# A two-layer trunk: two experts' results spread by TensorE, earlier gathers, entry by tile, retention in pairs

## The edit

Retention takes two heads at a time: their score matmuls alternate, their sums are made transposed (v as the weights, the decayed scores moving) into the two halves of one bank, copied by ScalarE and turned back. Experts 30 and 31 are no longer stored to HBM: a matrix of gates (slot by token) is made for them, and TensorE multiplies it with their results, into the same banks in which it rebuilds x from its two parts. The gathers wait for the store of expert 29 only; their sum is added last. The norm, the transposes and the split of x at a layer's entry, and the last norm, run tile by tile; GpSimd makes three of the four rests of x. The first weights of layer 1 are loaded behind the last expert's. Where fewer lines are shown, "..." stands.

```diff
+    for p in range(N_PAIR):
+        for n in range(2):
+            for i in (2 * n, 2 * n + 1):
+                for a in range(2):
+                    job("rs", 2 * p + a, i, bank=2 * (i - 2 * n) + a, releases=2 if i < NT - 1 else 1)
+            if p and n == 0:
+                job("o", "ret", p - 1)
+            job("T", 8 + 2 * p + n)
+        job("sum", p)
+    job("T", 14)
+    job("o", "ret", N_PAIR - 1)
...
+N_DIRECT = 2
+N_STORED = NE - N_DIRECT
+DIRECT_BANKS = [(4, 5), (6, 7), (0, 2), (1, 3)]
...
+        by_slot = [work[:, hot_at][:, n * S:(n + 1) * S] for n in range(N_DIRECT)]
+        direct = [xt[:, 4 * n:4 * n + 4, 2 * CAP:4 * CAP] for n in range(N_DIRECT)]
...
             for l in range(DEPTH):
-                sp.wait_ge(combined, NT + l * NT - 1)
-                passed(sp)
-                for n in range(N_FRONT):
+                for n in range(1, N_FRONT):
                     s, _, _ = FRONT[n]
+                    if n == 1 and l:
+                        for t in range(NT):
+                            sp.wait_ge(gathered[t], 32 * l)
...
+                if l + 1 < DEPTH:
+                    sp.wait_ge(main.up_done, CREDIT + (l + 1) * NE)
+                    passed(sp)
+                    load_piece(l + 1, 0)
...
-            sp.wait_ge(combined, NT + DEPTH * NT)
-            sp.dma_start(trn[:, 0:2, :].rearrange("p a s -> p (a s)"), norm_final.partition_broadcast(P)).then_inc(gain_loaded, 16)
+            sp.wait_ge(main.gate_done, CREDIT + DEPTH * NE)
+            sp.dma_start(ring[:, SLOT_UPPER, 0:D], norm_final.partition_broadcast(P)).then_inc(gain_loaded, 16)
...
+            def rest_of_x(l, t):
+                pool.wait_ge(x_upper_ready, l * NT + t + 1)
+                passed(pool)
+                cols = slice(t * P, (t + 1) * P)
+                pool.tensor_tensor(x_rest_r[:, :, cols], x_rest[:, :, cols], trn_r[:, :, cols].bitcast(F32),
+                                   ALU.subtract).then_inc(x_split, 1)
+            for t in range(NT - 1):
+                rest_of_x(0, t)
...
-                for e in range(NE):
+                for e in range(N_STORED):
...
-                row_stored(NE - 1)
+                row_stored(N_STORED - 1)
+                pool.sem_inc(y_free, N_DIRECT)
                 pool.wait_ge(dest_ready, l + 1)
...
+            def x_rms(l, t):
+                act.wait_ge(x_loaded[t], 16)
+                act.wait_ge(combined, l * NT + t + 1)
+                act.activation(nat[:, t, :], x[:, t, :], ACT.Square, accum_out=st[:, 2, t:t + 1]).then_inc(squared, 1)
+                rsqrt(l, 1 + t, 1, at=t)
+            def x_tile(l, t):
+                turned(l, "h", "g_mix", t, out=x_rest)
+                b, _, _, free = JOBS["h", t, 0]
+                act.wait_ge(emptied[b], CREDIT + l * FREES[b] + free)
+                b, _, _, free = JOBS["h", t, 1]
+                act.wait_ge(emptied[b], CREDIT + l * FREES[b] + free)
+                cols = slice(t * P, (t + 1) * P)
+                act.activation(trn_r[:, :, cols], x_rest[:, :, cols], ACT.Copy).then_inc(x_upper_ready, 1)
             for l in range(DEPTH):
                 for t in range(NT):
-                    act.wait_ge(x_loaded[t], 16)
-                    act.wait_ge(combined, l * NT + t + 1)
-                    square(t, l * 2 * NT)
-                rsqrt(l, 1, NT)
+                    x_rms(l, t)
+                    if l == 0 and t == 0:
+                        act.wait_ge(gains_loaded, 16 * DEPTH)
+                    if t:
+                        x_tile(l, t - 1)
                 if l == 0:
-                    act.wait_ge(gains_loaded, 16 * DEPTH)
-                for t in range(NT):
...
+                        for i in (2 * n, 2 * n + 1):
+                            if i == NT - 1:
+                                continue
+                            for a in range(2):
+                                b, _, free, _ = JOBS["rs", 2 * p + a, i]
+                                act.wait_ge(emptied[b], CREDIT + l * FREES[b] + free + 1)
+                                key = RETC["key_decay"].start + (2 * p + a) * NT + i
+                                act.activation(probs[:, a, KEY_AT[i] + P:KEY_AT[i] + S - i * P], bank[b][:, P:S - i * P],
+                                               ACT.Copy, scale=ret_t[:, key:key + 1]).then_inc(emptied[b], 1)
+                        projected(l, 8 + 2 * p + n)
+                        upper_part(l, U_QK + 4 + 2 * p + n)
+                        if (p, n) in ((0, 1), (1, 0)):
+                            exp_gate(2 + p)
...
+                    act.activation(pair_sum[p % 2], bank[b][:, :], ACT.Copy).then_inc(emptied[b], 1)
                 projected(l, 14)
...
+                for n in range(N_DIRECT):
+                    act.activation(by_slot[n], bank[2 * n][:, :], ACT.Copy).then_inc(main.gates_kept, 1)
                 act.wait_ge(main.hid_ready, CREDIT + l * NE + NE - 1)
                 gate_exponential(main, l * NE + NE - 1)
-                main_down(CYCLES, k - 1)
-                main_down(CYCLES, k)
+                for n in range(N_DIRECT):
+                    down_out(main, l * NE + N_STORED + n, None, n)
+                if l + 1 < DEPTH:
+                    upper_part(l + 1, 0)
+                for t in (2, 3):
+                    act.wait_ge(gathered[t], 32 * (l + 1))
+                    act.activation(got[2 * t], got[2 * t], ACT.Copy, scale=gates[:, 0, t:t + 1]).then_inc(main.scaled, 1)
...
+            def pair_scores(l, p, n):
+                for i in (2 * n, 2 * n + 1):
+                    for a in range(2):
+                        q, k, odd = qk_place("ret", 2 * p + a)
+                        part = slice(odd * HD, (odd + 1) * HD)
+                        b = begin(l, "rs", 2 * p + a, i)
+                        pe.matmul(bank[b][:, 0:S - i * P], qk[part, k, i * P:(i + 1) * P], qk[part, q, i * P:S],
+                                  start=True, stop=True).then_inc(filled[b], 1)
+            def sum_pair(l, p):
+                all_read(l, *(("rs", 2 * p + a, i) for a in range(2) for i in range(NT)), job=("sum", p))
+                b = JOBS["sum", p][0]
+                for i in range(NT):
+                    for a in range(2):
+                        h = 2 * p + a
+                        ins = pe.matmul(bank[b][a * HD:(a + 1) * HD, i * P:S], v_ret[:, i, h * HD:(h + 1) * HD],
+                                        probs[:, a, KEY_AT[i]:KEY_AT[i] + S - i * P], start=i == 0, stop=i == NT - 1,
+                                        skip_group_check=True)
+                ins.then_inc(filled[b], 1)
+            def turn_pair(l, p):
+                after(l, "sum", p)
+                b = begin(l, "o", "ret", p)
+                for t in range(NT):
+                    ins = pe.transpose(bank[b][:, t * P:(t + 1) * P], pair_sum[p % 2][:, t * P:(t + 1) * P], c["ident"])
                 ins.then_inc(filled[b], 1)
             def fox_scores(l, h, n):
@@ -1154,11 +1258,12 @@
             def pick_rows(E, n, width):
...
+            def turn_gates(E, n, marked, banks):
+                pe.wait_ge(E.gates_marked, n + 1)
+                for b, tiles in zip(banks, marked):
+                    for t in range(NT):
+                        for half in range(2):
+                            ins = pe.matmul(bank[b][half * CAP:(half + 1) * CAP, t * P:(t + 1) * P], tiles[t], c["ident"],
+                                            start=True, stop=True)
+                ins.then_inc(E.gates_turned, 1)
+            def rows_again(t):
+                for half in range(2):
+                    cols = slice(half * 512, (half + 1) * 512)
+                    for a, rows in enumerate((rows_upper, rows_rest)):
+                        pe.matmul(bank[DIRECT_BANKS[t][half]][:, :], ident_r[:, :],
+                                  rows[t][:, cols].rearrange("p (c m) -> p m c", c=4), start=a == 0, stop=False)
+            def spread(t, slots_of, results, start):
+                for n, (slot, y) in enumerate(zip(slots_of, results)):
+                    for half in range(2):
+                        part = slice(half * CAP, (half + 1) * CAP)
+                        ins = pe.matmul(bank[DIRECT_BANKS[t][half]][:, :], slot[part, t * P:(t + 1) * P], y[part],
+                                        start=start and n == 0, stop=n == len(results) - 1)
+                return ins
             def keep_running(b, n):
...
+                    if k == N_STORED - CYCLES * CYCLE:
+                        turn_gates(main, l, [[by_gate[0][:, t, n, :] for t in range(NT)] for n in range(N_DIRECT)], (0, 2))
...
+                pe.wait_ge(main.gates_kept, N_DIRECT * (l + 1))
+                rows_again(0)
+                rows_again(2)
+                pe.wait_ge(main.y_ready, CREDIT + (l + 1) * NE)
+                rows_again(1)
+                spread(0, by_slot, direct, False).then_inc(main.spread, 1)
```

(123 more changed lines are left out.)

178 lines of the change are left out of this document (89 added, 89 removed).

## The computation

```python
for l in range(DEPTH):                      # 2
    mix = mixer_block(rmsnorm(x, norm_mix[l]), w_in[l], ...)   # 6 retention, 5 stick-breaking, 5 forgetting heads of 64
    x = x + mix
    ffn = hier_moe(rmsnorm(x, norm_ffn[l]), ...)               # top-1 of 4 groups, then top-2 of its 8 experts
    x = x + ffn
return rmsnorm(x, norm_final)
# retention: o = ((q k^T) * decay) v, decay gamma^|t-s| inside a chunk of 64, gamma^(t-s) for earlier chunks
# expert: (silu(xb @ w_gate[e]) * (xb @ w_up[e])) @ w_down[e], 1024 -> 512 -> 1024, times the token's gate
```

## The kernel as it stood

| what | value |
|---|---|
| time, median of 3 runs (lowest to highest) | 1782.56 us (1782.11 to 1788.63) |
| profiled execution: its time, its span | 1785.89 us, 1783.9 us |
| PE, DVE, ACT, POOL busy, share of the span | 88%, 42%, 21%, 10% |
| mean granted clock of TensorE | 0.953 |
| DMA in the expert stage (1250 to 1700 us) | 98% busy, 407 GB/s |
| PE busy in 108 to 172 us (retention) | 63.9 of 64 us, granted clock 1.00 |
| PE busy in 860 to 890 us (between layers) | 3.5 of 30 us |
| PE busy in 1700 to 1784 us (the end) | 32.5 of 84 us |

### One profiled run, no edit

The page is one execution under the profiler, slowest core; times in us unless marked ns, Lnnn a source line. Parts: engine busy times, 40 slices in busy tenths (PEclk is TensorE's granted clock), DMA queues, the critical chain, the costliest instruction groups (busy, mean ns, idle before and its releaser), DMA issues.

```text
span 1783.9 us, 25244 instructions
## 1 busy us (share of the span) xinstructions
PE 1577.5 (88%) x10212; PEld 1118.5 (63%) x10212; DVE 754.1 (42%) x1439; ACT 371.2 (21%) x811; POOL 174.1 (10%) x127
## 2 busy tenths in 40 slices
PE   5999988999999989988299999889999999889870
PEld 4887867775665645554179888668656556545540
DVE  4435476345333323322553454652553334323325
ACT  4232455320000000000142325443100000000001
POOL 0000050010000000000200003201100000000003
PEclk8999989989999999999799999889899999999995
DMA  7991100268999999999562011030699999999984
GB/s 260 202 224 48 48 1 28 114 283 329 422 420 420 420 421 421 421 421 421 205 206 80 30 48 48 1 141 33 281 423 420 421 420 421 421 421 420 421 372 160
DMA packets 97327, 477.88 MB, mean 268 GB/s; under 512 B 12378, under 2 KB 32858, under 8 KB 48064
## 3 DMA queue, kind: packets, MB, share of 16 engines
q1 hardware_dynamic: 86736, 447.13, 61.7%
q0 software_dynamic: 10480, 29.12, 6.4%
HBM read 453.40 MB, written 31.20 MB: 272 GB/s over the span
## 4 chain that ended last, share of the span: by engine, by line
PE 63%; DMA 15%; SPq 11%; DVE 5%; ACT 3%; issue 2%; POOL 1%; POOLq 0%; DVEq 0%; ACTq 0%
PE bank L1054 22%; PE bank L1181 13%; SPq L565 11%; DMA ring<-w_down 7%; PE bank L1204 7%; DMA ring<-w_up 6%; PE bank L1169 5%; PE bank L1110 4%; PE bank L1096 3%; PE bank L1148 2%; PE bank L1212 2%; PE bank L1123 1%; DVE ring_r L1387 1%; PE bank L1291 1%; PE bank L1160 1%
## 5 line engine op out<-in xcount | busy, mean ns | idle before, releaser
L1181 PE MATMUL bank<-ring,work 128*64 128x256 f32 x3456 | 396.2, 382 | 34.5 <-DMA ring<-w_up 14.6
L1181 PEld LDWEIGHTS bank<-ring,work 128*64 128x64 f32 x3456 | 245.4, 137 | 178.1 <-issue 38.1
L1739 DVE COPY work<-bank 128x256 f32<-128x256 f32 x64 | 27.2, 424 | 445.1 <-PE bank L1190 445.1
L1054 PE MATMUL bank<-ring_r,trn_r 128*128 128x384 f32 (+3 forms) x768 | 205.4, 351 | 7.7 <-DVE v_log_r L1387 3.9
L1054 PE MATMUL bank<-ring_r 128*128 128x512 f32 (+3 forms) x512 | 183.1, 358 | 0.0
L1054 PE MATMUL bank<-trn_r,ring_r 128*128 128x512 f32 x512 | 170.1, 405 | 10.1 <-DVE ring_r L1387 7.3
L1054 PEld LDWEIGHTS bank<-ring_r,trn_r 128*128 128x128 f32 x768 | 138.2, 190 | 21.1 <-issue 6.0
L1387 DVE TENSOR_TENSOR ring_r<-ring,ring_r 128x1024 fp32r<-128x1024 f32 (+3 forms) x64 | 67.0, 1057 | 145.0 <-ACT ring_r L763 144.9
L1169 PE MATMUL bank<-work_r,nat_r 128*128 128x256 f32 x512 | 123.5, 283 | 0.0
L1054 PEld LDWEIGHTS bank<-trn_r,ring_r 128*128 128x128 f32 x512 | 97.3, 190 | 33.5 <-issue 12.9
L1725 DVE RECIPROCAL work<-work 128x256 f32<-128x256 f32 x64 | 112.2, 1753 | 2.2
(11 more groups left out here) (192 smaller groups left out, 2034.3 us busy)
## 6 DMA issues: line engine op xcount, KB each, us to landing
ring<-w_up SPq DMA_DIRECT2D x64, 2048.0 KB, 32.7
ring<-w_gate SPq DMA_DIRECT2D x44, 2048.0 KB, 31.0
region_qk<-w_down SPq DMA_DIRECT2D x22, 2048.0 KB, 32.9
ring<-w_down SPq DMA_DIRECT2D x22, 2048.0 KB, 31.6
v_log<-w_gate SPq DMA_DIRECT2D x20, 2048.0 KB, 32.9
trn<-w_down SPq DMA_DIRECT2D x20, 2048.0 KB, 32.9
ybuf<-zeros POOLq DMA_DIRECT2D x2, 4096.0 KB, 29.6
ring<-w_out SPq DMA_DIRECT2D x4, 2048.0 KB, 8.1
```

The costliest lines, as they stand in the source:

```text
L1054: ins = pe.matmul(dst, lhs, rhs, start=start and n == 0, stop=stop and n == 2)
L1181: ins = pe.matmul(dst[half * CAP:(half + 1) * CAP, 0:256], xt[:, k, column:column + CAP], w[:, h, j, half * 256:(half + 1) * 256], start=k ...
```

## Expected

Bounds: the serial passages between the layers and at the end, and retention, where TensorE never idles. Terms 16 + 17.5 + 3 + 18 - 12 = 42.5 us off 1782.6 us, given as about 1741 us, range 1724 to 1760 us.

## Timing with the edit

The kernel now needs 0.87% less time.

The changed kernel takes 1769.15 us (median of 4 runs, 1768.47 to 1769.69), the kernel before 1782.49 us in the runs beside it (1782.11 to 1788.63). The ratio is 0.9913, with a 95% interval of 0.9891 to 0.9934: 13.3 us, or 0.9%, faster. The direction was forecast, the size was not: 1769 us lies above the range of 1724 to 1760 us.

What follows compares the result with a forecast made beforehand.

Steps and rivals of the forecast that it cites:

- the passage between the layers: Last down matmuls of layer 0 to layer 1's first projection: 42.7 us was to become 26.5 us, a gain of 16 us.
- Tile-wise entry: Layer entry: four tiles at about 4 us on VectorE, 5 us for the last split; into layer 0 perhaps 3 us gained.
- the strongest way for the kernel to get slower: Gathers delay weights by 10 us, tile-wise chains save nothing, pair sums wait for evictions: about 1795 us; chance of slower 0.02.
- First sum of x 5.5 us after the last down matmuls: Between the layers: 5.5 us counted until tile 0 is spread, the first part of the 26.5 us.
- The end, forecast 17.5 us: Last copy to the span's end: of 41.5 us, 24 us should stay, a gain of 17.5 us.
- the 24 us counted for it: At the end: the time that should stay of the 41.5 us between the last copy and the span's end.
- Retention, forecast 18 us (10 to 24): Retention: cheaper pair sums and perhaps overlapping scores, 2.4 us more per pair; over six pairs 10 to 24 us, taken as 18.
- The cost of the early gathers, forecast 12 us: Expert stretch: 4 MB of gathers per layer beside weights still to come delay these 0 to 10 us; 6 us taken per layer.

## Looking back

### Why the prediction was wrong

The sum forecast 42.5 us; the traces have 16.4 us and the medians 13.3 us. (16 + 17.5 + 3 + 18 - 12 off 1782.6 us is 1740.1 us, not quite the 1741 us that the prediction gives.) The direction was right, and so were the gains at the end and in retention, though smaller than forecast. The layer entry was to be a gain and was none.

**The main cause.** The kernel got faster by its end (13.2 us: two results spread by TensorE and a last norm by tile, in place of store, gathers and one norm over all) and by retention in pairs (12.0 us in both layers). From these 25.2 us it lost 6.5 us at the start, where the entry made tile by tile put the first projection of layer 0 at 32.6 us instead of 26.1 us, and 2.6 us in the experts' stretches; the passage between the layers, which was to give 16 us, gave 0.3 us. With the entry over all four tiles put back and all else kept, the kernel took 1760.6 us, 8.5 us less. Against the forecast the traces miss 15.7 us between the layers, 9.5 us at the start, 6.0 us in retention and 4.3 us at the end. The early gathers were counted 9.4 us too dear, and that this error went the other way was luck: it hides part of what was missed.

**Tile-wise entry, forecast: 16 us between the layers and 3 us at the start. This step failed.** It counted four tiles at about 4 us on VectorE and 5 us for the last tile's split, 21 us in all, as if each engine worked through its own list. In the trace it is a ring through two in-order queues: on ScalarE the square of tile t+1 stands behind the copy of tile t-1, this waits for VectorE to scale tile t-1's transposes, and VectorE does that only after the root and the normalisation of tile t. The changed kernel's timeline at the start shows one turn of it, 5.5 us from square to square:

```profile
15.01 1.04 ACT L867 ACTIVATE nat<-x 128x1024 f32<-128x1024 f32 x1
15.37 2.33 POOL L704 TENSOR_TENSOR ring_r<-ring,trn_r 128x1024 fp32r<-128x1024 f32 x1 [14.93 <-ACT trn_r L879]
...
16.17 0.15 DVE L1556 TENSOR_SCALAR st<-st 128x1 f32<-128x1 f32 x1 [2.16 <-ACT nat L867]
16.36 0.20 ACT L788 ACTIVATE st<-st 128x1 f32<-128x1 f32 x1 [0.22 <-DVE st L1556]
...
16.93 0.80 DVE L1542 TENSOR_TENSOR st<-st 128x1 f32<-128x1 f32 x1 [0.60 <-ACT st L790]
...
18.14 0.75 DVE L1569 TENSOR_SCALAR nat<-x,st 128x1024 f32<-128x1024 f32 x1
18.81 0.68 DVE L1542 TENSOR_TENSOR ring<-bank,par_all 128x512 f32<-128x512 f32 x1
19.53 1.06 ACT L879 ACTIVATE trn_r<-ring 128x1024 fp32r<-128x1024 f32 x1 [1.71 <-DVE ring L1542]
20.50 1.04 ACT L867 ACTIVATE nat<-x 128x1024 f32<-128x1024 f32 x1
```

With the roots still by tile but all ahead of the copies, the kernel took 1761.6 us and the first projection came at 26.4 us. So at the start the order in the queues is the cause, not the number of small operations. Two orders share it: that edit also moved ScalarE's wait for the gains, which stood ahead of tile 1's square, behind the last root. With the constants and gains loaded ahead of x instead, the first projection came 25.2 us after the first square, against 28.5 us in the changed kernel and 22.3 us with the roots first. About 3.3 us are thus the wait for the tables and 2.9 us the ring. Between the layers the entry took 24.7 us from the first sum of x to the first projection, 3.7 us more than counted; roots first made it 22.5 us, one root for all tiles 21.3 us. The engines were never busy enough to show any of this; between 0 and 40 us VectorE works 17.7 us in either kernel. The prediction did name tile-wise chains that save nothing, for their many small handovers between engines, as part of the strongest way for the kernel to get slower, but put no term for them into its sum. (The 1795 us that it gave for that case is not worked out from its terms.)

**First sum of x 5.5 us after the last down matmuls. This step failed too, and it is the larger part between the layers: 12.2 us of the 15.7 us.** The first sum came after 17.7 us between the layers and after 10.9 us at the end. The step left out four things. TensorE stood idle 5.0 us (3.1 us at the end) before it began to rebuild x, so that by my estimate tile 0 was spread 11.5 us after the down matmuls; what it waited for the trace does not show. The gathered rows arrive later beside the next layer's 2 MB load: with that load held back until the gathers had landed, tile 3's rows were taken up 8.0 us after the last gather's issue instead of 13.4 us, the first sum came 4.8 us earlier as counted from the start of the last down matmuls, and the kernel took 1766.5 us instead of 1770.0 us. ScalarE's and VectorE's split of those weights stood ahead of the rows; moving only the split back gained nothing (1770.0 us), since the gathers stood right behind it. And VectorE passes a skipped overflow block, 2.3 to 2.7 us without a busy instruction, where in the kernel before it stood idle for 8.2 us in any case, waiting for the stores.

**The end, forecast 17.5 us: 13.2 us.** The mechanism was right. If the 24 us counted for it held the same 5.5 us to the first sum, the late first sum took 5.4 us (10.9 instead of 5.5 us), and the rest ran 1.1 us faster than counted.

**Retention, forecast 18 us (10 to 24): 12.0 us.** The mechanism was right, the overlap of the two row halves too: 2.69 us for the scores of two heads against 4.84 us. The Trainium skill says in TensorEngine Tiling (Array Packing), Key Properties, that different tiles of the array can run their weight loads and matmuls in parallel; by that rule, the trace agrees, with 1.8 times. With the overlap the prediction's own terms come to 24 us, and TensorE's work did fall by about 12 us in each layer. Half of that arrived. What was mis-sized is the wait, for which the sum has no term: TensorE waits 4.8 us for VectorE and ScalarE in each layer's retention, against 0.8 us before, and in layer 0 its granted clock was 0.89 in the stretch behind the longest wait.

**The cost of the early gathers, forecast 12 us: 2.6 us.** From retention to the last down matmuls the layers took 1.7 and 0.9 us longer, which is within what this stretch varies by from one execution to the next (663.3 to 673.6 us with the same code). What does stand in both layers is the wait before the last down matmuls, which grew from 0.8 to 2.5 us. The 4 MB did not delay the last weights in proportion to their bytes. What shared the queues to a cost was the pair of gathers and next load, which the forecast had not put together. No run here moves the gathers alone, so how much of the end's gain hangs on their early issue stays open.

### What to carry to other kernels

Before a stage is cut into tiles, write down each in-order engine's list and follow one tile around: if an engine's work for the next tile stands behind work for the last one that another engine must first release, the period is the sum of the whole turn, not the busiest engine's share. Put the operations that start chains (squares, roots) ahead of those that end them, and a wait for a late load behind all work that does not need it. When work is moved from behind a wait into it, look for what the wait used to hide: here a skipped block of 2.5 us and a load that now shares the queues with the gathers.

### What the runs showed of the hardware

VectorE is held up while GpSimd subtracts in SBUF, if its own operation reads two SBUF inputs. In the changed kernel's start:

```profile
26.17 2.35 POOL L704 TENSOR_TENSOR ring_r<-ring,trn_r 128x1024 fp32r<-128x1024 f32 x1 [3.06 <-ACT trn_r L879]
26.84 1.12 ACT L807 ACTIVATE ring<-bank,par_all 128x128 f32<-128x128 f32 x4
26.97 2.62 DVE L1542 TENSOR_TENSOR ring_r<-ring,ring_r 128x1024 fp32r<-128x1024 f32 x1 [2.07 <-ACT ring_r L820]
29.52 0.68 DVE L1542 TENSOR_TENSOR ring<-bank,par_all 128x512 f32<-128x512 f32 x1
```

The same VectorE operation takes 1.22 us alone. GpSimd's ends at 28.52 us and VectorE's 1.07 us later, so VectorE seems to have done nothing until GpSimd was done. A small operation of the root met the same: VectorE's operation on two 128x1 columns took 0.80 us (16.93 to 17.73 us) beside GpSimd's subtraction that ended at 17.70 us, and 0.16 us for tile 0, when GpSimd was idle. An operation that reads a PSUM bank and one table kept its length of about 0.7 us inside GpSimd's work, as between the layers in the kernel with the entry over all four tiles:

```profile
890.51 6.97 POOL L704 TENSOR_TENSOR ring_r<-ring,trn_r 128x1024 fp32r<-128x1024 f32 x3 [32.97 <-ACT trn_r L883]
890.67 0.69 DVE L1547 TENSOR_TENSOR ring<-bank,par_all 128x512 f32<-128x512 f32 x1 [0.18 <-PE bank L1126]
```

The Trainium skill says in SBUF — State Buffer, SBUF: two separate sides, that a VectorE operation with two SBUF inputs and a GpSimd operation that reads SBUF lock each other out: whichever starts first holds the shared ports for its whole instruction. The trace agrees for GpSimd first; the other order does not occur in these rows. Giving three of the four subtractions of x to GpSimd thus lengthened operations on VectorE's path, by 0.6 us in a tile's root and by 1.4 us at the first weights. No run here gives the subtractions back to VectorE, so what the move costs or gains on the whole stays open.
